# Products that nobody reads, on TensorE, in four stretches where it waits

**Profiler page.** How to read it: one execution, slowest core, us unless ns; L and a number is a source line. 1 busy time by engine, 2 the same in 40 slices (tenths; PEclk the granted TensorE clock), 3 DMA queues, 4 the chain that set the end, 5 groups by cost and what they waited for, 6 DMA issues and landing times.

```text
span 2447.6 us, 30686 instructions
## 1 busy us (share of the span) xinstructions
PE 2394.7 (98%) x12004; PEld 2033.5 (83%) x12004; DVE 1667.7 (68%) x1979; ACT 1178.1 (48%) x1484; POOL 57.8 (2%) x42
## 2 busy tenths in 40 slices
PE   8999999999999999997999999999999999999998
PEld 8989787888888888886888888887888888888886
DVE  5884656777677677677666776555777557765775
ACT  5443445544544534545544443445655345544554
POOL 0330000000000000000000000000000000000000
PEclk9999999999999999998999999999999999999999
DMA  6444465887888888874987886554555655556554
GB/s 243 132 135 158 163 196 197 292 289 272 286 286 277 272 291 280 274 276 164 352 288 277 268 296 242 184 198 155 189 189 182 198 189 189 189 190 191 188 183 153
DMA packets 152206, 549.01 MB, mean 224 GB/s; under 512 B 17792, under 2 KB 19072, under 8 KB 151296
## 3 DMA queue, kind: packets, MB, share of 16 engines
q1 hardware_dynamic: 152064, 547.05, 66.2%
HBM read 544.89 MB, written 2.10 MB: 223 GB/s over the span
## 4 chain that ended last, share of the span: by engine, by line
PE 93%; DVE 3%; ACT 2%; issue 1%; DMA 0%; POOL 0%; SPq 0%; DVEq 0%; ACTq 0%
PE bank L415 20%; PE bank L417 20%; PE bank L416 20%; PE bank L398 7%; PE mis L398 7%; PE bank L402 3%; PE mis L402 3%; PE bank L386 2%; PE bank L387 2%; PE bank L388 2%; PE mis L416 1%; PE mis L415 1%; PE mis L417 1%; PE mis L519 1%; PE mis L489 1%
## 5 line engine op out<-in xcount | busy, mean ns | idle before, releaser
L1150 DVE TENSOR_TENSOR wlo<-raw,whi 128x1024 fp32r<-128x1024 f32 x824 | 1004.8, 1224 | 692.1 <-ACT whi L738 689.0
L738 ACT ACTIVATE whi<-raw 128x1024 fp32r<-128x1024 f32 x824 | 868.3, 1059 | 1089.6 <-PE bank L417 665.1
L415 PE MATMUL bank<-whi,xs 128*128 128x512 f32 x1152 | 456.8, 397 | 4.8 <-DVE wlo L1150 3.0
L417 PE MATMUL bank<-wlo,xs 128*128 128x512 f32 x1152 | 450.4, 391 | 0.0
L416 PE MATMUL bank<-whi,xs 128*128 128x512 f32 x1152 | 450.2, 391 | 0.0
L415 PE MATMUL bank<-whi,hs 128*128 128x512 f32 x1072 | 418.6, 390 | 1.3 <-DVE wlo L1150 1.3
L417 PE MATMUL bank<-wlo,hs 128*128 128x512 f32 x1072 | 417.2, 389 | 0.0
L416 PE MATMUL bank<-whi,hs 128*128 128x512 f32 x1072 | 417.2, 389 | 0.0
L415 PEld LDWEIGHTS bank<-whi,xs 128*128 128x128 f32 x1152 | 217.6, 189 | 51.1 <-issue 7.3
L417 PEld LDWEIGHTS bank<-wlo,xs 128*128 128x128 f32 x1152 | 217.3, 189 | 45.9
L416 PEld LDWEIGHTS bank<-whi,xs 128*128 128x128 f32 x1152 | 217.8, 189 | 44.0 <-issue 0.2
(11 more groups left out here) (195 smaller groups left out, 2096.2 us busy)
## 6 DMA issues: line engine op xcount, KB each, us to landing
raw<-wstream SPq DMA_DIRECT2D x824, 512.0 KB, 4.3
aring<-astream SPq DMA_DIRECT2D x192, 512.0 KB, 5.0
x<-xt SPq DMA_DIRECT2D x4, 512.0 KB, 6.7
gate<-rows SPq DMA_DIRECT2D x2, 1024.0 KB, 7.6
gvb<-gvrow SPq DMA_DIRECT2D x8, 256.0 KB, 5.1
out<-acc SPq DMA_DIRECT2D x2, 640.0 KB, 3.6
pw<-poolw SPq DMA_DIRECT2D x1, 1024.0 KB, 10.1
gmix<-rows SPq DMA_DIRECT2D x1, 1024.0 KB, 5.2
```

The source lines that it names most:

```text
L415: pe.matmul(o, h, whi[:, slot, c], start=first and k == 0, stop=False)
L417: mm = pe.matmul(o, h, wlo[:, slot, c], start=False, stop=last and k == UK - 1)
L738: act.activation(whi[:, slot, :], raw[:, slot, :], ACT.Copy).then_inc(hi_ready, 1)
L1150: dve.tensor_tensor(wlo[:, slot, :], raw[:, slot, :], whi[:, slot, :].bitcast(F32), ALU.subtract).then_inc(lo_ready, 1)
```

**Starting point.**

| what | us |
|---|---|
| time, median of 3 runs (lowest to highest) | 2447.62 (2442.64 to 2448.43) |
| the profiled execution: its own time / its span | 2449.41 / 2447.6 |
| TensorE matmuls busy | 2394.7 (98% of the span) |
| VectorE busy | 1667.7 (68%) |
| ScalarE busy | 1178.1 (48%) |

**Task.**

```python
def first_block(x, w_in, ...):
    h = rmsnorm(x, norm_mix_pre[l])
    proj = h @ w_in[l]                       # opening
    ...
    mix = jnp.concatenate([y_pool, y_hgrn], axis=-1) @ w_out[l]
    x = x + rmsnorm(mix, norm_mix_post[l])
    h = rmsnorm(x, norm_mlp_pre[l])
    ff = jnp.square(jax.nn.relu(h @ w_mlp_in[l])) @ w_mlp_out[l]      # entry 1
    x = x + rmsnorm(ff, norm_mlp_post[l])

def second_block(...):
    n_l = modulate(rmsnorm_2(h_lat, norm_g[i, 0]), m_l[:, :, 0], m_l[:, :, 1])
    y_l = chunk_mlp_mix(n_l, ...)            # entry 2
    h_lat = h_lat + m_l[:, :, 2] * y_l
    n_l = modulate(rmsnorm_2(h_lat, norm_g[i, 1]), m_l[:, :, 3], m_l[:, :, 4])
    h_lat = h_lat + m_l[:, :, 5] * conv_ffn(n_l, ...)      # entry 3
    return rmsnorm_2(h_lat, final_g)
```

**Patch.** A helper `busy` issues products of a 128x128 fp32 tile with itself into `mis[3]`, where the next transposes or products overwrite them. It is called four times, with fixed counts: 17 products of `ones` once `cst` is up, and 16, 48 and 21 products of `eye` ahead of `enter(1)`, `enter(2)` and `enter(3)`.

```diff
+            def busy(times, operand):
+
+                for _ in range(times):
+                    pe.matmul(mis[3][:, 0:P], operand[:, :], operand[:, :], start=True, stop=True)
+
...
             pe.wait_ge(cst, 1)
+            busy(17, ones)
             pe.wait_ge(first_arrived, 32)
             enter(0)
...
             pe.wait_ge(mix_lo, 8)
+            busy(16, eye)
             enter(1)
...
             pe.wait_ge(ada_read, 4)
+            busy(48, eye)
             enter(2)
...
+            busy(21, eye)
             enter(3)
```

**Estimate beforehand.** TensorE, busy for 98% of the span, was taken to bound the kernel. Of 9 us in all, half of the opening's and three quarters of the rest were counted: 6.3 us, giving 2441.3 us, range 2437.5 to 2446.

**After the run.** The edit hardly moved the run time (-0.14%).

| | before | after |
|---|---|---|
| time, median of 20 runs (lowest to highest), us | 2447.73 (2442.64 to 2450.05) | 2443.78 (2441.73 to 2448.41) |
| ratio of after to before, 95% interval | | 0.9986 [0.998, 0.9993] |
| profiled execution: own time / span, us | 2449.41 / 2447.6 | 2448.01 / 2446.1 |
| TensorE matmuls busy, us | 2394.7 | 2410.3 |

The change made the kernel 3.4 us faster by the ratio (0.0014 of 2447.7; the interval spans 1.7 to 4.9 us; the two medians lie 4.0 us apart), a real gain but within 0.3%. The execution that was profiled is one of the slowest of the changed kernel, 4.2 us above its median, and shows what can go wrong with it.

A forecast was written before the change was run, and what follows sets the result against it.

The forecast's parts named there:

- within 0.3%: Whole kernel: the outcome that its time changes by no more than 0.3%, chance 0.53, beside faster 0.43 and slower 0.04.
- The idle stays, the slow stretch behind it can go: Stage starts: waits for first transposes remain; slow matmuls behind, 2.3, 1.4, 2.5, 1.8 us, can go; all together 9 us.
- The products take 3.7, 11 and 4.8 us and end just before the data: Three entries: 16, 48 and 21 products fit the idle; the opening's 17 take 7.8 us at half clock.
- Three quarters of the entries' gain are kept: Three entries: of 1.4, 2.5 and 1.8 us, plus 0.5 each in the second and third, three quarters counted.
- the 1.4 us of the forecast: First entry: 7 narrower matmuls ran slow, an excess of about 1.4 us that could go.
- Half of the opening's 2.3 us is kept: Opening: 25 slow matmuls cost about 2.3 us; half counted, as the clock may fall in 3 us before the first matmul.
- unless a wait appears: Whole kernel: condition on TensorE being the bound, 98% busy; time saved is not taken back by another engine otherwise.
- If the clock fell in spite of the products, 2463 us: Entries: products would take twice as long, end 3, 9 and 4 us behind the data; kernel about 2463 us.

**Why the prediction was nearly right.**

The forecast was 6.3 us faster, 2441.3 us in a range of 2437.5 to 2446; measured were 2443.78 us and 3.4 us faster, with "within 0.3%" as the likelier side. The forecast's terms (half of 2.3, three quarters of 6.7) add up to 6.2 and not 6.3. The main cause of the gain is the clock at three stage entries: with the products ahead of these entries alone the kernel was 5.1 us faster (ratio 0.9979). The main cause of what is missing is the opening, the start of the kernel: with its products alone the kernel gained nothing and may have lost (ratio 1.0009, interval 1.0 to 1.0018). Where TensorE got through the opening's first matmuls at full clock, it ran into a wait of 3.2 us for a late load of weights and lost the clock there.

- "The idle stays, the slow stretch behind it can go": right for entries 2 and 3. The norm's chain over ScalarE and VectorE ended the waits as before, and in the second entry TensorE did 10 matmuls in 2 us instead of 6. Forecast for entries 2 and 3 were 3.0 and 2.3 us at most, the profile after shows 2.9 and 2.2.
- "The products take 3.7, 11 and 4.8 us and end just before the data": right, 3.74, 10.88 and 4.85 us, 0.2 to 0.9 us ahead. The opening's 17 took 5.63 us and not 7.8, as the clock rose while they ran; no data waited for them.
- "Three quarters of the entries' gain are kept", 5.0 us: the sum came out (5.1), the split did not, so the agreement is luck. Entries 2 and 3 kept nearly all, 5.1 us in the profile where 4.0 were counted. Entry 1, counted with some 1 us, kept nothing in the profile after: its clock fell in the gaps of 0.67 and 1.31 us behind the first transposes, in all three profiled executions that had products only ahead of them. With five more products in that gap it was held and the entry was 1.5 us shorter, the 1.4 us of the forecast.
- "Half of the opening's 2.3 us is kept": the step that failed. The prediction asked only whether the clock would outlast the 3 us between the opening's transposes and its first matmul. In the profile after it did, and the first unit of weights (a block of 512 KB, unit 0) ended 2.3 us earlier, as summed. What the prediction missed stood further on: TensorE's next supply had 0.8 us of slack. In the kernel before, the token features that go with unit 3 were ready at 24.1 us and TensorE came at 24.85 us. In the kernel after it was free at 22.4 us and waited 3.2 us for them, because ScalarE had to take the weights of unit 4 first and these landed only at 22.45 us. Of the 3.2 us some 1.7 are TensorE's earlier coming, and 1.5 are a later landing (20.97 us in the trace before). The wait then took the clock as well, some 2.5 us more in slow matmuls. The opening sentence of the prediction held the condition ("unless a wait appears") and the sum did not look for it.
- That this wait is the cause and not a companion is shown by two kernels with products in every gap, also between the transposes and the first matmul. With the loads in their old order the kernel took 2445.16 us (ratio 0.9987), and its trace has the wait again (3.02 us) and the fall of the clock behind it; with 1.6 MB of parameters loaded after unit 7, out of the way of unit 4, it took 2439.98 us (0.9965), with neither. The same later loads in the kernel without products gave 0.9995, no difference. In the changed kernel without the added products they gave 0.9983, where the profile shows the clock already lost ahead of the first matmul. So the opening needs both: a clock held to the first matmul, and weights that come in time. Another order of work on ScalarE, with the features ahead of unit 4's weights, was not tried.
- "If the clock fell in spite of the products, 2463 us": it did not fall under them in any of the six kernels that had them, by one profiled execution of each.

The Trainium skill ("TensorE: Matmul & The Clock Gate", section "Part 1: The HAM clock gate") says that the engine is throttled by default and that one kernel shows a differing number of slow matmuls from run to run. The traces here agree: the products that begin the changed kernel ran as 11 records in the stretch from 2 to 4 us and as 18 from 4 to 6 us, and with the same code in the opening, the kernel before ran all 24 matmuls of its first unit slow, the one with products in the entries alone about 21.

**What to carry to other kernels.**

Work that only keeps TensorE's clock costs nothing where its idle is fixed by another engine and the work ends before the data come, and it can save what the slow matmuls behind the gap cost (5.1 us here at three entries); count it at the gap, and fill also the short waits between the first transposes and the first matmul (1.5 us more at entry 1). Before an early stretch is made faster, look a few units ahead for how much slack the next supply has: here it was 0.8 us against a gain of 2.3 us, and the wait that appeared cost the clock a second time. A transfer that nobody needs soon should not stand in front of one that is needed next.

**What was not expected of the hardware.**

- The clock outlasted 3.0 us without work in one profiled execution (9.25 to 12.24 us) and not in two others with the same code there. At entries 2 and 3 it outlasted 1.5 us ahead of the first matmul, at entry 1 it was lost around a gap of 1.31 us, behind transposes that had a gap of 0.67 us among them: from the first of them to the first matmul TensorE was busy for 1.96 of 4.08 us, at entry 2 for 1.71 of 3.20. What decides was not tried.
- In the opening the column PEclk is no guide before the first change of level: in the kernel before it reads 1.00 from 12 to 18 us, though the matmuls there started 0.213 us apart, against 0.120 later. So the opening's clock is told by the pitch.
- Unit 4's weights, asked for at 12.3 to 12.5 us in every kernel with the early parameters, landed between 20.8 and 21.0 us in the three profiled executions whose first unit ran wholly or partly slow, and at 22.45 us in the two where it ran at full clock. The DMA engines were full in all of them (share 1.0, some 400 GB/s). Whether the landing moves with TensorE's pace, and why, stays open.
- The times of the opening's products scatter more: with the entries' products alone eleven runs lay within 2.2 us, with the opening's alone within 7.3 us. That fits an opening that goes one way or the other, but the slower executions of the latter were not profiled.
